# A joined two-block kernel: first norm in tiles, modulation rows turned by two transfers, output projection by column halves

## The diff under test

1. **Start.** The identity (128 columns of the constants) is loaded first, then x in four tiles, each with its own semaphore. The gain comes in a load of its own on ACT. The root of each tile follows its square on ACT; DVE takes the reciprocal and scales a copy of the identity by it; PE multiplies each 128x128 block of x with that copy, which transposes and scales at once, into all eight banks. ACT and DVE read out by turns with the gain. Row loads and the other constants move to SP's queue behind `u`'s weights, POOL's six loads wait for `u`, and the row transposes on PE stand between the four groups of `u`.
2. **Sums and merges.** `GC`'s sums move from POOL to DVE; POOL makes wo0's weight sums before ga1's and gb1's; merge(1,0) comes ahead of DVE's last step of gb1.
3. **Modulation.** The accumulators are PSUM banks 0 to 3; ACT copies each finished one to `modacc`.
4. **Columns.** The 16 one-column products go; SP writes the two rows to DRAM and reads them back as columns, behind the load of `iz`.
5. **Projection.** Half 0 of all four token tiles, then half 1 of each with the logits. Expert load 5 waits for half 0 alone.

```diff
-    unit("-n1", "A" * 8)
+    unit("-n1", "AD" * 4)
...
-    unit("-gs", "DD")
+    unit("-gs", "D")
...
-    unit("wp1", "DDDD" + "AAD" + "DD" + "AAD" + "DD" + "AAD" + "AAD")
+    unit("wp1", "DDDD" + "DD" + "AAD" + "D" + "AAD" + "D" + "AAD" + "AAD")
...
+        POOL_SUMS = SEVEN[:4] + ["wo0", "ga1", "gb1", "wo1"] + FF
...
-                if name == "wo0":
-                    def merged_sum(i, ins):
-                        ins.then_inc(sem("gc_sums"), 1)
-                        pool.wait_ge(sem("gc_sums"), i + 1)
-
-                    visited(pool, "gb1", "M4")
-                    pool.wait_ge(sem("merged"), 4)
-                    left_sums(TT, GC, OHS, merged_sum)
...
+        mod_parts = lambda m: [(0, 512 * m)] + ([(8, 6144 + 512 * m)] if m < 4 else [])
+        mod_jobs = lambda m: sum(len(mod_parts(i)) for i in range(m))
+        mod_bank = lambda m, i: PB[2 * (m % 2) + i]
+
+        def act_mod(act, m):
+
+            act.wait_ge(sem("mod_unit_used"), m + 1)
+            for i, (_, o) in enumerate(mod_parts(m)):
+                nc.scalar.activation(modacc[:, o:o + 512], mod_bank(m, i)[:], ACT.Copy).then_inc(sem("mod_copied"), 1)
...
             g = first_group["-gs"]
-            evacuated(pe, g - 4)
-            for i in range(16):
-                vec = by_eight(modb[:, D * (1 + i // KD):D * (2 + i // KD)])[:, i % KD]
-                l = nc.tensor.matmul(PB[g % 4][:, i:i + 1], vec, ident[:, 0:1], start=True, stop=True)
-            l.then_inc(sem("group_done"), 1)
...
             mixed_half(1, 0, 0, 4)
-            loaded(pe, "wp1")
             pe.wait_ge(sem("delta_update"), N_DVE["o", 1, NPAIR - 1])
-            mixed_half(0, 1, 0, 4)
-            mixed_half(1, 1, 0, 4)
-            evacuated(pe, g)
+            mixed_half(2, 0, 0, 4)
+            mixed_half(3, 0, 0, 4)
+            pe.wait_ge(sem("shift_moved"), 32)
...
-                for h in range(2):
-                    if k >= 2:
-                        evacuated(pe, WPG[k][h] - 4)
-                    mixed_half(k, h, 4 if k < 2 else 0, 8).then_inc(sem("group_done"), 1)
+                if k >= 2:
+                    evacuated(pe, WPG[k][1] - 4)
+                mixed_half(k, 1, 0, 8).then_inc(sem("group_done"), 1)
...
+            for k in range(KT):
+                mixed_half(k, 0, 4, 8).then_inc(sem("group_done"), 1)
+            loaded(pe, "wp1")
             mixed(0)
...
-            for k in range(KT):
-                for h in range(2):
+            for h in range(2):
+                for k in range(KT):
...
+            sp.wait_ge(sem("group_done"), last_group["wp0"])
+            load(5, 1)
             sp.wait_ge(sem("group_done"), last_group["wp1"])
-            load(5, 1)
...
-            sp.dma_start(res, a["x"][0].rearrange("(k p) d -> p k d", p=P)).then_inc(sem("x_loaded"), 16)
-            sp.dma_start(cst[:], a["consts"]).then_inc(sem("consts_loaded"), 16)
+            sp.dma_start(cst[:, 0:P], a["consts"][:, 0:P]).then_inc(sem("ident_loaded"), 16)
+            for k in range(KT):
+                sp.dma_start(res[:, k], x_tile(k)).then_inc(sem(f"x_loaded{k}"), 16)
...
+                    sp_rows(sp)
+                    sp.dma_start(cst[:, P:CW], a["consts"][:, P:CW]).then_inc(sem("consts_loaded"), 16)
...
+                if name == "iz":
+                    sp.wait_ge(sem("raw_zero"), 1)
+                    sp.dma_start(shift_rows.rearrange("(o n) -> o n", o=1), modb[0:1, D:3 * D]).then_inc(sem("shift_moved"), 16)
+                    sp.wait_ge(sem("shift_moved"), 16)
+                    sp.dma_start(gsc.rearrange("p (t c) -> p t c", t=2), shift_rows.rearrange("(t p c) -> p t c", t=2, p=P)).then_inc(
+                        sem("shift_moved"), 16)
...
+            for k in range(KT):
+                pe.wait_ge(sem("ident_scaled"), k + 1)
...
+                for c in range(KD):
+                    l = nc.tensor.matmul(PB[c][:, k * P:(k + 1) * P], res[:, k, c * P:(c + 1) * P], scaled_ident[:, k],
+                                         start=True, stop=True)
...
+            u_group(1)
             pe.wait_ge(sem("rows_loaded"), 16 * N_ROWS)
...
+            u_group(2)
             pe.wait_ge(sem("ldt_spread"), 1)
...
+            for k in range(KT):
+                act.wait_ge(sem(f"x_loaded{k}"), 16)
+                nc.scalar.activation(at(136, 4), res[:, k], ACT.Square, accum_out=st[:, 0, k:k + 1]).then_inc(sem("squares"), 1)
+                act.wait_ge(sem("squares"), SQUARES["n1"] + k + 1)
+                nc.scalar.activation(st[:, 3, k:k + 1], st[:, 0, k:k + 1], ACT.Sqrt, scale=1.0 / D,
+                                     bias=st[:, 7, 0:1]).then_inc(sem("root_first"), 1)
...
+                if 0 < FF.index(name) <= 12:
+                    act_mod(act, FF.index(name) - 1)
...
+            for k in range(KT):
+                dve.wait_ge(sem("root_first"), k + 2)
+                do(V.reciprocal(st[:, 4, k:k + 1], st[:, 3, k:k + 1]))
+                TS(scaled_ident[:, k], ident, st[:, 4, k:k + 1], None, ALU.mult).then_inc(sem("ident_scaled"), 1)
...
+                passed.n += 1
+                if passed.n == 6:
+                    merge(1, 0)
...
-            dve_first(dve, "gb1")
-            merge(1, 0)
+            dve_first(dve, "gb1", last_merge_between)
             merge(1, 1)
+            left_sums(TT, GC, OHS, sums_of("wo"))
...
+                        if m >= 2:
+                            dve.wait_ge(sem("mod_copied"), mod_jobs(m - 1))
+                    for i, (s, o) in enumerate(mod_parts(m)):
+                        acc = mod_bank(m, i)[:]
...
+            loaded(pool, "u")
```

More of the change, by code:

```diff
@@ L310, in program @@
     wp = first_group["wp1"]
-    WPG = [(wp + o, wp + o + 1) for o in (0, 2, 7, 12)]
-    XTG = [(wp + o, wp + o + 1) for o in (4, 9, 14, 17)]
-    LGG = [wp + o for o in (6, 11, 16, 19)]
-    last_group["wp0"] = last_group["wp1"] = WPG[3][1] + 1
+    WPG = [(wp + k, wp + o) for k, o in enumerate((4, 5, 9, 13))]
+    XTG = [(wp + o, wp + o + 1) for o in (6, 10, 14, 17)]
+    LGG = [wp + o for o in (8, 12, 16, 19)]
+    last_group["wp0"], last_group["wp1"] = WPG[3][0] + 1, WPG[3][1] + 1
     with ExitStack() as ctx:
@@ L685, in pool_seven @@
             TT = nc.gpsimd.tensor_tensor
-            for n, name in enumerate(SEVEN):
-                user = SEVEN[n - 1] if n and weight_sums(name) is not OWS else None
-                if name == "wo1":
-                    user = "gb1"
+            for name in POOL_SUMS:
+                user = {"gs0": None, "wo0": None, "ga1": "gb0", "wo1": "gb1"}.get(name, SEVEN[SEVEN.index(name) - 1])
                 last = "M4" if user and by_rows(user) else "M3"
@@ L2588, in _ @@
         def _(act):
-            act_loads(act)
-            act.wait_ge(sem("x_loaded"), 16)
-            act_squares(act, res, KT, at(136, 4), "n1")
-            act_root(act, KT, "n1")
+            act.dma_start(gain, a["norm_mix_g"][0].rearrange("(r p) -> r p", p=P)).then_inc(sem("gain_loaded"), 16)
+            act.wait_ge(sem("eps_ready"), 1)
+            nc.scalar.activation(st[:, 6, 0:1], st[:, 7, 0:1], ACT.Sqrt).then_inc(sem("root_first"), 1)
+            act.wait_ge(sem("gain_ready"), 1)
+            nc.scalar.activation(gain_col, PB[7][:, 0:KD], ACT.Copy).then_inc(sem("gain_ready"), 1)
+            for k in range(KT):
[4 more added lines that the diff above has]
+                                     bias=st[:, 7, 0:1]).then_inc(sem("root_first"), 1)
+            act.wait_ge(sem("gain_ready"), 2)
+            g0 = first_group["-n1"]
+            for c in range(0, KD, 2):
+                act.wait_ge(sem("group_done"), g0 + c + 1)
+                nc.scalar.activation(xT[:, c], PB[c][:], ACT.Copy, scale=gain_col[:, c:c + 1]).then_inc(sem("act_evac"), 1)
             act.wait_ge(sem("cols_turned"), 2)
@@ L2994, in mod @@
                             ins = STT(acc, W[name][:, k], s_col, acc, ALU.mult, ALU.add)
-                        if k == KD - 1 and s == jobs[-1][0]:
+                        if k == KD - 1 and s == mod_parts(m)[-1][0]:
                             ins.then_inc(sem("mod_unit_used"), 1)
```

107 lines of the change are left out of this document (58 added, 49 removed).

## The program it belongs to

```python
def first_block(...):
    xn = rmsnorm(h, norm_mix_g[l])
    h = h + mixer_block(xn, w_in[l], b_in[l], ...)     # u, conv gates, GLU, w_out
    h = h + squared_relu_mlp(rmsnorm(h, norm_mlp_g[l]), w_ff1[l], w_ff2[l])
    ...
    return rmsnorm(h, norm_final_g)

def trunk_layer(...):
    mod_x = jnp.split((jax.nn.silu(c) @ w_mod + b_mod)[:, None, :], 6, axis=-1)
    mod_c = jnp.split((jax.nn.silu(c_ctx) @ w_mod + b_mod)[None, None, :], 6, axis=-1)
    ...                                  # q, k, v, z, Fourier part, bidirectional gated delta rule
    x = x + mod_x[2] * mixer_output(fx, ox, zx, onorm_g, w_out)
    x = x + mod_x[5] * moe_ffn(modulate(rmsnorm_2(x, norm2_g), mod_x[3], mod_x[4]),
                               w_group, b_group, w_router, b_router, w_gate, w_up, w_down)
```

## The kernel as it stood

| | us |
|---|---|
| median of 3 runs | 2109.96 (2107.92 to 2113.22) |
| profiled execution, its own time | 2110.72 |
| its span | 2109.1 |
| PE matmuls busy | 1881.1 (89%) |
| DVE busy | 1077.5 (51%) |
| POOL busy | 664.3 (31%) |
| ACT busy | 309.3 (15%) |
| mean granted TensorE clock | 0.946 |

### Its profile

The page is one execution under the profiler, slowest core; times in us unless marked ns, Lnnn a source line. Parts: engine busy times, 40 slices in busy tenths (PEclk is TensorE's granted clock), DMA queues, the critical chain, the costliest instruction groups (busy, mean ns, idle before and its releaser), DMA issues.

```text
span 2109.1 us, 24750 instructions
## 1 busy us (share of the span) xinstructions
PE 1881.1 (89%) x9607; PEld 1215.3 (58%) x9607; DVE 1077.5 (51%) x1724; ACT 309.3 (15%) x571; POOL 664.3 (31%) x567
## 2 busy tenths in 40 slices
PE   5999999998998999999999999999978998775264
PEld 3433333687887888887356599998432322232132
DVE  3397968337599986535794134555242333111015
ACT  2100000010221012103112243331130000000001
POOL 1244444127336445630000466640011112222220
PEclk9999999999999999999998999999989999887687
DMA  5212121232244455531110999616079999999996
GB/s 194 80 46 74 43 77 41 79 120 80 82 165 154 160 189 183 190 120 40 40 41 16 401 413 409 273 41 240 0 276 382 368 393 393 391 406 413 410 376 278
DMA packets 117006, 425.85 MB, mean 202 GB/s; under 512 B 10328, under 2 KB 11549, under 8 KB 108573
## 3 DMA queue, kind: packets, MB, share of 16 engines
q1 hardware_dynamic: 99872, 393.86, 48.6%
q0 software_dynamic: 10240, 22.17, 3.0%
q10 hardware_dynamic: 6781, 8.27, 1.1%
HBM read 335.83 MB, written 88.43 MB: 201 GB/s over the span
## 4 chain that ended last, share of the span: by engine, by line
PE 77%; DMA 11%; DVE 6%; issue 3%; ACT 2%; ACTq 1%; DVEq 0%; POOLq 0%; POOL 0%
PE pb L863 23%; PE pb L680 21%; PE pb L1095 11%; DMA arena<-in_w_up_dram 10%; PE pb L1963 6%; PE pb L1987 3%; PE pb L1008 2%; PE pb L1944 2%; DVE arena L2994 2%; PE pb L2535 1%; PE pb L2547 1%; PE pb L1953 1%; PE pb L1101 1%; DVE arena L782 1%; PE pb L1936 1%
## 5 line engine op out<-in xcount | busy, mean ns | idle before, releaser
L680 PE MATMUL pb<-arena 128*128 128x256 f32 x2464 | 540.4, 382 | 20.6 <-DVE arena L794 6.2
L680 PEld LDWEIGHTS pb<-arena 128*128 128x128 f32 x2464 | 471.0, 192 | 90.0 <-DVE arena L794 7.0
L863 PE MATMUL pb<-arena 128*128 128x512 f32 (+1 forms) x1152 | 473.9, 571 | 1.3 <-ACT arena L854 1.3
L863 PEld LDWEIGHTS pb<-arena 128*128 128x128 f32 x1152 | 217.4, 190 | 253.5 <-issue 248.6
L1095 PE MATMUL pb<-arena 128*128 128x128 f32 x2016 | 232.0, 277 | 0.9 <-DVE arena L1635 0.9
L1095 PEld LDWEIGHTS pb<-arena 128*128 128x128 f32 x2016 | 229.1, 193 | 2.4 <-DVE arena L1635 1.3
L1963 PE MATMUL pb<-arena 128*64 128x512 f32 x640 | 155.2, 630 | 43.8 <-DMA arena<-in_w_up_dram 42.3
L2994 DVE SCALAR_TENSOR_TENSOR arena<-arena,sc 128x512 f32<-128x512 f32 x112 | 155.1, 1405 | 3.0
L1893 POOL DMA_DIRECT2D expert_rows<-arena x96 | 48.7, 507 | 313.3 <-issue 275.7
L1944 PE MATMUL pb<-arena 128*32 128x256 f32 x1088 | 84.1, 462 | 64.8 <-DMA arena<-in_w_up_dram 62.8
L1963 PEld LDWEIGHTS pb<-arena 128*64 128x64 f32 x640 | 47.0, 145 | 133.6 <-issue 133.2
(11 more groups left out here) (453 smaller groups left out, 2062.5 us busy)
## 6 DMA issues: line engine op xcount, KB each, us to landing
expert_rows<-arena SPq DMA_DIRECT2D x6, 12288.0 KB, 77.6
arena<-in_w_gate_dram SPq DMA_DIRECT2D x32, 2048.0 KB, 26.9
arena<-in_w_up_dram SPq DMA_DIRECT2D x32, 2048.0 KB, 21.9
arena<-in_w_down_dram SPq DMA_DIRECT2D x32, 2048.0 KB, 25.2
arena<-in_w_in_dram SPq DMA_DIRECT2D x16, 2048.0 KB, 8.0
arena<-in_w_ff_dram SPq DMA_DIRECT2D x16, 2048.0 KB, 8.0
arena<-in_w_mod_dram SPq DMA_DIRECT2D x12, 2048.0 KB, 8.0
arena<-in_w_out_dram SPq DMA_DIRECT2D x4, 2048.0 KB, 10.3
```

Source lines behind the costliest of these rows:

```text
L680: ins = nc.tensor.matmul(bank[:, 256 * p:256 * p + 256], l[:, j, P * p:P * p + P], r[:, j], start=(j == 0), stop=(j == nk - 1))
L863: l = nc.tensor.matmul(o, lhs[i], rhs[i], start=(i == 0), stop=(i == n - 1))
```

## Timing with the edit

New time over old: 0.9843, so faster.

The changed kernel took 2077.43 us (median of 4 runs, 2073.15 to 2078.61) against 2109.03 (4 runs, 2107.92 to 2113.22) of the kernel before beside it: a ratio of 0.9843, 95% interval 0.9823 to 0.9863. The profiled execution took 2078.61 us, its span is 2077.0; the forecast was 2078. The span fell by 32.1 us, the forecast's sum was 31.6.

What follows compares the result with a forecast made beforehand. PE's chain until about 1570 us, then an expert weight stream of unchanged length, was taken to bound the kernel; -13.5+2-10.6-9.5 = -31.6 from 2110.0 gives 2078 us, range 2069 to 2092 (own range 2073 to 2083).

Steps and rivals of the forecast that it cites:

- start: Kernel start: tiled x and scaled-identity products begin u at 15.0 us; minus 13.5 us, bounds -15.5 and -8.5.
- merges and sums: Merges before wo0: reordered merge and sums meet POOL's wo1 sums; plus 2 us, between -1 and +3.5.
- modulation in PSUM: f1 products: PSUM accumulators at 0.72 us an operation remove PE's waits in 560:700; minus 10.6 us, bounds -12 and +86.
- columns by transfers: Before the output projection: the 7.50 us one-column stage goes and the next products take 14.0; minus 9.5 us.
- projection order: Output projection by halves: same 64 products and same chain behind the last; zero, at worst +1.5 us.
- the compute route: Start: last x tile at 9.3 us, then squares, scaling, eight products at 0.25 and evacuation, ending at 14.3 us.
- The landing of x: Start: the last tile of x, with the identity 2.16 MB, is in at about 9.3 us.
- the cover: Start: later DVE tables and ACT sines still finish before PE wants `bbd_ready`, with 9 us left.
- the bounds given: Start: -15.5 us if u's weights land at 13 us, -8.5 if they land at 20.
- two engines in turn beside `wo1`'s sums: Merges: DVE and POOL take turns reading SBUF, so a merge operation takes 2.19 us against 1.24 alone.
- the sums on DVE are in time behind the product's 3.45: wo0: merged-tile sums moved to DVE are ready when its second product's 3.45 us end, so the next follows.
- The rival that DVE still paces f1: f1: PSUM operations as slow beside POOL, or other sums set the pace; modulation gives nothing, 2089 us; chance 0.12.

Runs made afterwards that it cites:

- run 5: Changed kernel with the whole start of the kernel before put back, all other parts as changed; median 2094.0 us, ratio 0.9921 to the kernel before.
- 2: Changed kernel, but POOL waits for all four merges before making wo1's weight sums; ratio 0.9833 to the kernel before.
- 3: Changed kernel with merge(1,0) back behind gb1's last step, all else as changed; ratio 0.9862 to the kernel before.
- 4: Changed kernel with the modulation accumulators back in SBUF and ACT's copies removed; ratio 0.9930 to the kernel before.
- 12: Kernel before with only the modulation accumulators moved to PSUM, with ACT's copies; ratio 0.9928 to the kernel before.
- 6: Changed kernel with the 16 one-column products back on PE and without the two transfers; ratio 0.9898 to the kernel before.
- 7: Changed kernel with the old output projection order, expert load 5 behind all of it; ratio 0.9846 to the kernel before.
- run 1: Changed kernel with 14 unused identity products on PE before the first tile of x; ratio 0.9839 to the kernel before.

## Review

### Why the prediction came out right

The sum was right, and by chance closer than its terms: start and merges gave 3.1 us less each than forecast, modulation and columns 3.2 and 1.1 more, and 2.4 came from where nothing was changed. In us: the forecast, what the pair of profiles gives, and what the run with that part alone turned gives:

| term | forecast | profiles | alone |
|---|---|---|---|
| start | -13.5 | -10.4 | +11.0 at B without it (run 5) |
| merges and sums | +2 | +5.1 | 1.0 to 1.7 place, the rest collision (2, 3) |
| modulation in PSUM | -10.6 | -13.8 | 12.5 (4, 12) |
| columns by transfers | -9.5 | -10.6 from D to the wait for weights | 9.6 in the stage (6) |
| projection order | 0 | | 0.1 (7) |
| not foreseen | | C to D -1.7, the stream -0.7 | |
| sum | -31.6 | -32.1 | |

**Start.** The step that failed is the compute route, "eight 128x128 products at 0.25 us each" behind the last tile. That counts only the last tile's share. The tiles come every 1.36 us and the eight products of one cost 1.83 us (run 1) and twice that while PE is slow, so PE falls behind from the first tile on. 32 products from 7.56 end at 16.7, the forecast had 13.3. The trace of the kernel before could have shown both prices: it turns the same 32 blocks of x with one entry each, a transposition, where the product takes two, and these too begin slowly. Its first row below is at the start, the second the same line later:

```profile
23.06 5.26 PE L847 MATMUL pb<-cst,arena 128*128 128x128 f32 x32
...
552.30 2.40 PE L847 MATMUL pb<-cst,arena 128*128 128x128 f32 x20 [0.92 <-DVE arena L794]
```

That is 0.164 us an entry at the start and 0.120 later. At 0.120 the eight blocks of a tile would take 1.0 us by transposition, less than the 1.36 between tiles (an estimate; rows would have to be scaled apart, and no run has it). The landing of x (9.33 against 9.3) and of `u`'s weights (14.91 against 15), the cover (9.3 us against 9) and the products of `u` were right. The result is inside the bounds given.

**Merges.** Two steps failed. The mechanism, two engines in turn beside `wo1`'s sums, was named, and mis-sized: 2.19 us an operation was taken from a merge beside POOL's sums of 128x512, but `wo1`'s sums are of 128x1024 (2.35 alone, 3.3 here), and the merge took 3.26. Only two of the three operations met it, so this makes 1.4 us: on the clock of the kernel before, 10.4 us later, `wo0`'s second product comes at 509.5, where the forecast had 508.1. The second step is "the sums on DVE are in time behind the product's 3.45". The forecast read the 5.18 us between the product and the next one before as a late sum of POOL's. But by the starts of the 16 entries only 0.2 us were a wait; the rest is the entries themselves, the first seven of them at a granted clock of 0.50, as in the window above. That stayed, and the next product comes 5.3 us behind, not 3.45: another 1.9 us. So moving the sums gave nothing, and +5.1 lies outside the +3.5 of the upper bound. On the long rows of the merges the Trainium skill, SBUF — State Buffer, section Who interferes with whom, adds that issue order decides which of the two engines waits. The trace agrees: DVE's 3.26 us from 486.66 end 1.1 us behind POOL's 3.39 from 485.45, and POOL's 3.20 from 488.92 end 2.2 us behind DVE's. They take turns, one pair of operations every 3.3 us.

**Modulation.** Right in place and cause; 0.75 against the 0.72 us taken. The size counted one window, 560 to 700 us, and took its 10.6 us for waits; 7.8 of them were (0.94, 1.08 and 5.82), the others slower entries behind (granted clock 0.65 from 677 to 681 and 0.78 from 681 to 690 us). Over the whole stretch waits gave 8.6 us and slower entries 5.3, and 1.7 of the 5.3 are the last second product's 5.41 us, which run 12 has with PSUM too. The rival that DVE still paces f1 fell with PE's 1408 entries in one piece.

**Columns.** Right with both halves, the stage and the clock behind it, and run 6 shows the second: 15.81 us come back with the one-column products and not without them. Of what the profiles give beyond 9.6, 0.6 us are expert 0's first 32 entries, 9.30 us against 9.92; with transfers they take 8.52 to 10.08 from profile to profile, so these need not be the part's. The rest is left open.

**Clock.** -1.7 us from C to D aren't the change's. This stretch has the same program in all fourteen profiles and takes 331.9, 330.2 or 328.6 to 328.8 us; the difference sits in the one-column products of the delta rule's start and the unit behind them. It is seen in the granted clock: over the first 5 us of these products it is 0.75 in the kernel before, 0.83 in the changed one and 1.00 in run 3, and 0.50 to 0.56 in the 3 us behind. The kernel before and seven others have the first value. The changed kernel, run again, had it too, with a B to C 4.0 us longer, and a ratio of 0.9874 against 0.9843. Its gain is thus 27 to 33 us by the two ratios, where the forecast's own range, 2073 to 2083, has 27 to 37.

The two medians of this one kernel, 2077.43 and 2083.79, differ by ten times the 0.6 us that lie between the first and the forecast: that closeness is luck. Still open: what sets when the clock falls and comes back, and the length of PE's slow beginning, from one execution to the next. Run 5 bears the start's term out at `f1_00`, not by its time.

### What to carry to other kernels

When work arrives in pieces, compare the consumer's time for one piece with the distance of the pieces: if it is longer, all pieces count, not the last one. Before work of one engine is put where another engine is idle, look up whether VectorE reads two inputs from SBUF there while GpSimd reads SBUF too; here a reordering that filled idle time cost 5 us, and holding back sums that nobody yet needed gave 4 of them back. A distance between two products is not all wait: look at the granted clock over it first. A pause of PE can cost more than its length (behind the one of 5.82 us 880 entries took 192.36 us, 2.3 more than at the changed kernel's rate), but two runs behind the same pause can differ. And sums of small terms should be checked term by term, since one run of a whole change can't tell offsetting errors from a right forecast.

### What was not expected of the hardware

- VectorE reads and writes a PSUM accumulator at the price of an SBUF one that POOL leaves alone: 754 against 750 ns for 128x512 float32. Beside POOL it stays at 755 in PSUM and has a mean of 2135 in SBUF.
- PE's first 128x128 float32 products took 0.226 us an entry and later ones 0.114, a factor of two, while the profile's granted clock said 1.00 in both. The 64 entries of the start took 9.06 to 10.25 us in eight profiles of the same code there.
- A collision of DVE and POOL costs both: 1.23 and 2.36 us alone, 3.26 and 3.20 to 3.39 together.
- Behind a pause of 1.98 to 2.00 us the same 56 entries took 12.35 us in nine profiles and 14.04 in a tenth (run 12), with the granted clock at 1.00 in the changed kernel and at 0.50 from 489 to 491 us in run 12.
